# The first block's input products take x times the norm weight; the tokens' factors are applied where products leave their banks

### What does this kernel compute?

```python
xn = rms_norm(h, mix_norm_w[l])            # x * rsqrt(mean(x*x) + eps) * weight
proj = jnp.einsum('bsd,de->bse', xn, w_in[l])
q, f_logit, i_v, g, lru_x, lru_gate = jnp.split(proj, ...)      # 512 columns each
f = lb + (1.0 - lb) * jax.nn.sigmoid(f_logit)
log_f, k, v, qf = jnp.log(f), 1.0 - f, i_v, jax.nn.silu(q)
# hgrn2: chunks of 32 tokens; b = cumsum(log_f); scores from qf*exp(b) and k*exp(-b);
# a state per chunk; output normed, times silu(g)
# rglru: xc = conv(lru_x); gates from xc; h = scan(a, b_in); y = h * gelu(lru_gate)
mixed = jnp.concatenate([o_hg, o_lru], axis=-1)
h = h + jnp.einsum('bse,ed->bsd', mixed, w_out[l])
```

### What does the change do?

The sum of squares and its root no longer stand ahead of the products. ScalarE writes the high part of x times the norm weight straight from x (`scale=vc("mix", k)`), VectorE the rest in one instruction. Products f begin on these, and the sum of squares runs in the middle of the second bank of f. VectorE multiplies each finished bank by the tokens' factors (`scaled`), ScalarE's functions read the result from SBUF; v, which has tokens on the partitions, takes its factors as a scale for each partition in the copy out of its bank, from a small transpose. The forget gate f is finished on ScalarE in place of VectorE, and the factor 0.5 of the gelu moves into the product that gives y.

```diff
@@ -351,6 +351,7 @@
...
         rtok, ws = small[:, 0:1], small[:, 2:4]
+        rtok0 = small[:, 144:146]
         qry = [sq[:, 0:512], sq[:, 512:1024]]
@@ -392,10 +393,10 @@
...
         def sync(e):
+            e.dma_start(vv[:, :], vecs).then_inc(s_vec, 16)
             for i in range(4):
...
             e.dma_start(cs[:, 0:NFIRST], cst[:, 0:NFIRST]).then_inc(s_cst, 16)
-            e.dma_start(vv[:, :], vecs).then_inc(s_vec, 16)
             for u, src in enumerate(units):
@@ -439,7 +440,7 @@
...
-            def gemm(us, name, until, mid=None, fresh=None):
+            def gemm(us, name, until, mid=None, fresh=None, paced=None):
                 b = bank(until)
@@ -459,7 +460,7 @@
...
                     for k in range(KD):
-                        product(o, u, kc(k), k, hi_of, lo_of, k == 0, False)
+                        product(o, u, kc(k), k, hi_of, lo_of, k == 0, False, (paced, k) if paced and i == 0 else False)
                     e.wait_ge(*rest_of(u))
@@ -536,17 +537,22 @@
...
             keep_clock(10, hT[:, 0:128])
-            e.wait_ge(s_cst, 16)
-            sums("n0", (0, 8), (AN, ("n0", "ln")))
+            def first_sums():
+                e.wait_ge(s_cst, 16)
+                sums("n0", (0, 0), (AN, ("n0", "ln")))
+
+            gemm(U_f[0:2], ("f", 0), (VH, ("fx", 0)), paced="n0")
+            gemm(U_f[2:4], ("f", 1), (VH, ("fx", 1)), mid=first_sums)
             e.wait_ge(s_cst2, 16)
-
-
-            gemm(U_f[0:2], ("f", 0), (AH, ("sf", 0)), fresh="n0")
-            gemm(U_f[2:4], ("f", 1), (AH, ("sf", 1)))
-            gemm(U_qq[0:2], ("qq", 0), (VH, ("qs", 0)))
-            gemm(U_qq[2:4], ("qq", 1), (VH, ("qs", 1)))
-            gemm(U_lx[0:2], ("lx", 0), (AL, ("lx", 0)))
-            gemm(U_lx[2:4], ("lx", 1), (AL, ("lx", 1)))
+            gemm(U_qq[0:2], ("qq", 0), (VH, ("qx", 0)))
+            gemm(U_qq[2:4], ("qq", 1), (VH, ("qx", 1)))
+            gemm(U_lx[0:2], ("lx", 0), (VL, ("lx", 0)))
+            gemm(U_lx[2:4], ("lx", 1), (VL, ("lx", 1)))
+            b = where["rtok0"] = bank((AN, "rtok0"))
+            e.wait_ge(*AN.at(("n0", "rstd")))
+            for tile in range(2):
+                mm = e.matmul(pb[b][:, tile:tile + 1], rstd[:, tile * 128:tile * 128 + 128], c_("ident")[:, 0:1], start=True, stop=True)
+            mm.then_inc(*PN.up("rtok0"))
             e.wait_ge(*VH.at("ks"))
@@ -608,13 +614,13 @@
...
             for i in range(2):
-                gemm(U_lg[2 * i:2 * i + 2], ("lg", i), (AL, ("lg", i)), mid=lambda: (inter_step(2 * i), state_step(2 * i + 1)))
+                gemm(U_lg[2 * i:2 * i + 2], ("lg", i), (VL, ("lg", i)), mid=lambda: (inter_step(2 * i), state_step(2 * i + 1)))
                 inter_step(2 * i + 1)
                 state_step(2 * i + 2)
-            gemm(U_g[0:2], ("g", 0), (VH, ("gs", 0)), mid=lambda: (inter_step(4), state_step(5)))
+            gemm(U_g[0:2], ("g", 0), (VH, ("gx", 0)), mid=lambda: (inter_step(4), state_step(5)))
             inter_step(5)
             state_step(6)
-            gemm(U_g[2:4], ("g", 1), (VH, ("gs", 1)), mid=lambda: inter_step(6))
+            gemm(U_g[2:4], ("g", 1), (VH, ("gx", 1)), mid=lambda: inter_step(6))
             inter_step(7)
@@ -1056,18 +1062,22 @@
...
             e.preload_act_table_set(LNEXP)
+            first = la.fill(1)
+            e.wait_ge(s_vec, 16)
             for k in range(KD):
...
                     e.wait_ge(s_x[k // 2], 16)
+                e.activation(hi_of(k), hk(k), ACT.Copy, scale=vc("mix", k)).then_inc(*XHI.up(("n0", k)))
+                if k == 1:
+                    split(first[0:1])
+            split(first[1:2])
+            split(la.fill(2))
+            for k in range(KD):
                 square("n0", k)
+            split(la.fill(3))
             e.wait_ge(s_cst, 16)
-            e.wait_ge(s_vec, 16)
-            split(la.fill(1))
             root("n0")
             inv_root("n0")
-            x_hi("n0")
-            e.wait_ge(s_cst2, 16)
-            split(la.fill(3))
             e.wait_ge(*VH.at("e0"))
@@ -1079,17 +1089,21 @@
...
                 take(U_f[2 * i:2 * i + 2])
-                e.wait_ge(*USED.at(U_f[2 * i + 1]))
-                e.activation(half(sf, i), pb[where["f", i]][:, :], ACT.Sigmoid).then_inc(*AH.up(("sf", i)))
+                e.wait_ge(*VH.at(("fx", i)))
+                e.activation(half(sf, i), half(sf, i), ACT.Sigmoid).then_inc(*AH.up(("sf", i)))
+                if i == 0:
+                    e.wait_ge(*VH.at("oml"))
+                e.wait_ge(*AH.at(("sf", i)))
+                for h in (2 * i, 2 * i + 1):
+                    e.activation(one_(ff, h), one_(sf, h), ACT.Identity, scale=oml[:, h:h + 1], bias=lbd[:, h:h + 1]).then_inc(*AH.up(("ff", h)))
             for i in range(2):
                 take(U_qq[2 * i:2 * i + 2])
-                e.wait_ge(*USED.at(U_qq[2 * i + 1]))
-                e.activation(half(qs, i), pb[where["qq", i]][:, :], ACT.Sigmoid).then_inc(*AH.up(("qs", i)))
+                e.wait_ge(*VH.at(("qx", i)))
+                e.activation(half(qs, i), half(qdec, i), ACT.Sigmoid).then_inc(*AH.up(("qs", i)))
                 if i == 0:
...
             e.preload_act_table_set(LNEXP)
-            for h in range(4):
-                e.wait_ge(*VH.at(("ff", h)))
+            e.wait_ge(*AH.at(("ff", 3)))
             e.activation(lf, ff, ACT.Ln).then_inc(*AH.up("lf"))
@@ -1098,19 +1112,17 @@
...
                 take(U_lx[2 * i:2 * i + 2])
-                e.wait_ge(*USED.at(U_lx[2 * i + 1]))
-                if i == 0:
-                    e.wait_ge(*XHI.at(("n0", 7)))
-                    e.wait_ge(*XLO.at(("n0", 7)))
-                e.activation(half(lx, i), pb[where["lx", i]][:, :], ACT.Copy).then_inc(*AL.up(("lx", i)))
             for tile in range(2):
...
             take(U_i[0:2])
+            e.wait_ge(*PN.at("rtok0"))
+            e.activation(rtok0, pb[where["rtok0"]][:, 0:2], ACT.Copy).then_inc(*AN.up("rtok0"))
             take(U_i[2:4])
             e.wait_ge(*USED.at(U_i[3]))
+            e.wait_ge(*AN.at("rtok0"))
             for tile in range(2):
-                e.activation(half(vtok, tile), pb[where["v"][tile]][:, :], ACT.Copy).then_inc(*AH.up(("v", tile)))
+                e.activation(half(vtok, tile), pb[where["v"][tile]][:, :], ACT.Copy, scale=rtok0[:, tile:tile + 1]).then_inc(*AH.up(("v", tile)))
             e.preload_act_table_set(SIGM)
@@ -1129,10 +1141,6 @@
...
                 take(U_lg[2 * i:2 * i + 2])
-                e.wait_ge(*USED.at(U_lg[2 * i + 1]))
-                if i == 0:
-                    e.wait_ge(*AH.at("enb"))
-                e.activation(half(lg, i), pb[where["lg", i]][:, :], ACT.Copy).then_inc(*AL.up(("lg", i)))
                 e.wait_ge(*VL.at(("g3", i)))
@@ -1148,10 +1156,8 @@
...
                         e.activation(ah_of(k), one_(th_, k - 4), ACT.Copy).then_inc(*XHI.up(("wo", k)))
-                e.wait_ge(*USED.at(U_g[2 * i + 1]))
-                if i == 0:
-                    e.wait_ge(*VH.at("qd"))
-                e.activation(half(gs, i), pb[where["g", i]][:, :], ACT.Sigmoid).then_inc(*AH.up(("gs", i)))
+                e.wait_ge(*VH.at(("gx", i)))
+                e.activation(half(gs, i), half(lg, i), ACT.Sigmoid).then_inc(*AH.up(("gs", i)))
             e.preload_act_table_set(LNEXP)
@@ -1536,14 +1542,28 @@
...
+            def scaled(dst, bank_, st_, name):
+
+                rs = one_(rstd, 0).unsqueeze(1).broadcast_to([128, 2, T])
+                e.tensor_tensor(v3(dst, T), v3(pb[bank_][:, :], T), rs, MUL).then_inc(*st_.up(name))
+
+            first = la.fill(1)
+            e.wait_ge(s_vec, 16)
+            for k in range(KD):
+                if k % 2 == 0:
+                    e.wait_ge(s_x[k // 2], 16)
+                e.wait_ge(*XHI.at(("n0", k)))
+                e.scalar_tensor_tensor(out=lo_of(k), in0=hk(k), scalar=vc("mix", k), in1=hi_of(k).bitcast(F32), op0=MUL,
+                                       op1=SUB).then_inc(*XLO.up(("n0", k)))
+                if k == 1:
+                    split(first[0:1])
+            split(first[1:2])
+            split(la.fill(2))
             for k in range(KD - 1):
                 part("n0", k)
+            split(la.fill(3))
             e.wait_ge(s_cst, 16)
-            e.wait_ge(s_vec, 16)
-            split(la.fill(1))
-            normed("n0", lambda k: vc("mix", k), one_(rstd, 0))
             e.wait_ge(s_cst2, 16)
-            split(la.fill(3))
             e.wait_ge(s_pos, 16)
@@ -1567,15 +1587,6 @@
...
-            e.memset(scT, 0.0).then_inc(*VH.up("sc0"))
-            for i in range(2):
-                take(U_f[2 * i:2 * i + 2])
-                e.wait_ge(*AH.at(("sf", i)))
-                if i == 0:
-                    e.wait_ge(*VH.at("oml"))
-                for h in (2 * i, 2 * i + 1):
-                    e.tensor_scalar(one_(ff, h), one_(sf, h), oml[:, h:h + 1], lbd[:, h:h + 1], MUL, ADD).then_inc(*VH.up(("ff", h)))
-
             n = [0]
@@ -1583,6 +1594,10 @@
...
```

(58 more changed lines are left out.)

### What did one profiled run look like?

The page is one execution under the profiler, slowest core; times in us unless marked ns, Lnnn a source line. Parts: engine busy times, 40 slices in busy tenths (PEclk is TensorE's granted clock), DMA queues, the critical chain, the costliest instruction groups (busy, mean ns, idle before and its releaser), DMA issues.

```text
span 1135.5 us, 14403 instructions
## 1 busy us (share of the span) xinstructions
PE 1018.7 (90%) x5146; PEld 711.0 (63%) x5146; DVE 850.7 (75%) x1789; ACT 419.9 (37%) x839; POOL 289.9 (26%) x262
## 2 busy tenths in 40 slices
PE   7999999999999999999999998787867887767896
PEld 7999999999998877966655554233323333223342
DVE  6988699999867984686797776776776677677555
ACT  5646544445356654352322231221221122122121
POOL 0000000000000000144555544444444444445440
PEclk9999999999999999999999999989999999998999
DMA  9633479889828334599999999999999999999995
GB/s 358 223 136 106 149 256 360 329 302 334 308 77 326 138 112 154 224 381 421 422 420 420 422 420 421 422 421 421 421 422 422 421 422 421 422 421 422 420 422 215
DMA packets 68183, 378.61 MB, mean 333 GB/s; under 512 B 7568, under 2 KB 7952, under 8 KB 35600
## 3 DMA queue, kind: packets, MB, share of 16 engines
q0 software_dynamic: 37152, 268.45, 57.0%
q1 hardware_dynamic: 29808, 106.09, 25.4%
q10 hardware_dynamic: 1152, 3.15, 0.8%
HBM read 376.61 MB, written 1.05 MB: 333 GB/s over the span
## 4 chain that ended last, share of the span: by engine, by line
PE 51%; DMA 32%; DVE 11%; ACT 3%; issue 2%; SPq 0%; POOL 0%; DVEq 0%; ACTq 0%; POOLq 0%
DMA ring_sb<-in_peer,idsb 32%; PE pb L437 8%; PE pb L440 8%; PE pb L940 7%; PE pb L943 7%; PE pb L465 5%; DVE ring_lo L1484 2%; PE pb L894 2%; DVE ring_sb L2179 2%; PE pb L655 2%; PE pb L880 2%; PE pb L819 1%; PE pb L466 1%; PE pb L484 1%; PE pb L482 1%
## 5 line engine op out<-in xcount | busy, mean ns | idle before, releaser
L2179 DVE CUSTOM_DVE_ANT_0 ring_sb<-ring_sb,arena 128x1024 f32<-128x1024 f32 x138 | 168.8, 1224 | 73.5 <-DMA ring_sb<-in_peer,idsb 72.2
L940 PE MATMUL pb<-ring_sb,arena 128*128 128x512 f32 x276 | 153.5, 639 | 74.0 <-ACT arena L1418 74.0
L2280 POOL DMA_INDIRECT ring_sb<-in_peer,idsb x136 | 155.8, 1146 | 213.0 <-PE pb L943 190.2
L437 PE MATMUL pb<-xhi,whi 128*128 128x256 f32 x704 | 178.8, 289 | 2.9 <-DVE arena L1913 2.0
L2280 POOL DMA_INDIRECT arena<-in_peer,idsb x38 | 41.6, 1094 | 539.6 <-DVE idsb L2070 475.0
L440 PE MATMUL pb<-xlo,whi 128*128 128x256 f32 x704 | 175.8, 285 | 0.2
L1413 ACT ACTIVATE arena<-arena 128x4 f32<-128x4 f32 (+2 forms) x77 | 15.7, 205 | 432.2 <-DVE arena L2179 432.1
L1484 DVE TENSOR_TENSOR ring_lo<-ring_sb,whi 128x1024 fp32r<-128x1024 f32 x126 | 147.5, 1217 | 11.2 <-ACT whi L1004 11.1
L943 PE MATMUL pb<-ring_sb,arena 128*128 128x512 f32 x276 | 148.8, 622 | 0.0
L940 PEld LDWEIGHTS pb<-ring_sb,arena 128*128 128x128 f32 x276 | 52.0, 200 | 146.6 <-issue 145.5
L437 PEld LDWEIGHTS pb<-xhi,whi 128*128 128x128 f32 x704 | 134.7, 191 | 6.9 <-issue 3.2
(11 more groups left out here) (393 smaller groups left out, 1781.8 us busy)
## 6 DMA issues: line engine op xcount, KB each, us to landing
ring_sb<-in_ada SPq DMA_DIRECT2D x48, 512.0 KB, 5.5
ring_sb<-in_w_gu SPq DMA_DIRECT2D x44, 512.0 KB, 6.8
ring_sb<-in_w_in SPq DMA_DIRECT2D x38, 512.0 KB, 7.7
ring_sb<-in_w_down SPq DMA_DIRECT2D x22, 512.0 KB, 5.9
ring_sb<-in_w_out SPq DMA_DIRECT2D x16, 512.0 KB, 3.5
ring_sb<-in_w_q SPq DMA_DIRECT2D x8, 512.0 KB, 4.0
whi_rows<-in_w_q SPq DMA_DIRECT2D x6, 512.0 KB, 9.3
ring_sb<-in_peer,idsb POOLq DMA_INDIRECT x136, 27.2
```

The lines of the kernel that those rows point to most:

```text
L437: e.matmul(o, hi_w(u)[:, c], xh(k), start=start, stop=False, skip_group_check=skip)
L940: mm = e.matmul(pb[4 + 2 * tile][:, :], dgr[col % 8], o[:, 1024:1536], start=begin, stop=end)
L2179: e.tensor_tensor_reduce(o, o, h2t[tile], 1.0, 0.0, MUL, ADD, aa[:, col:col + 1]).then_inc(*VD.up(("dot", col)))
L2280: e.indirect_dma_start(rows_at[s], None, peer, bass.IndirectOffsetOnAxis(ap=idsb[:, col:col + 1], axis=0)).then_inc(s_row[s], 16)
```

### How fast was the old version?

| | |
|---|---|
| time, median of 3 | 1139.51 us (1138.46 to 1139.93) |
| the profiled execution: its time, its span | 1137.43 us, 1135.5 us |
| TensorE busy over the span | 1018.7 us (90%) |
| VectorE, ScalarE busy over the span | 850.7 us (75%), 419.9 us (37%) |
| TensorE busy 0:160 us | 152.25 us |
| VectorE busy 30:60 us, in three tens | 8.92, 9.97, 9.79 us |
| Sigmoid of one bank on ScalarE (L1087), 128x512 | 0.60 us |
| Ln over 128x1024 on ScalarE (L1093) | 1.06 us |
| split of a unit, ScalarE (L1004) and VectorE (L1484) | 1047 ns, 1217 ns mean |
| granted TensorE clock, 0:160 us | 1.00 in every stretch |

### What was expected?

TensorE was taken as the limit only after its first product, VectorE's queue as the next stop, before the transposes. With the early gain gone, 1.2 + 2.0 + 0.5 = 3.7 us slower gave 1143.2 us, range 1138.3 to 1147.0.

### What happened to the run time?

The kernel now needs 0.6% more time.

The changed kernel takes 1145.07 us (median of 6, 1144.25 to 1147.56) against 1138.99 us before (median of 6, 1137.73 to 1139.93): a ratio of 1.006, 95% interval 1.0049 to 1.007, so 6.1 us slower. The profiled execution is one of 1144.25 us with a span of 1142.4 us, 6.9 us above the span before.

A forecast was written before the change was run, and what follows sets the result against it.

The forecast's parts named there:

- TensorE's earlier start: At the kernel's start: first product near 8 us instead of 14.50, the four f units ending some 3.5 us earlier.
- The transposes: Before the scan: bank multiplication, Sigmoid, table load and Ln put scan at about 45, transposes at about 51.2 us; TensorE's gain gone.
- the 3 us of the forecast: VectorE's new idle time on the way to the scan: about 3 us.
- The products of v: Two lru_x multiplications (1.3 us) push the convolution's end from 63.63 past v's end at 64.81: 1.2 us lost.
- g: At the g products, two multiplications and a ScalarE round trip for the Sigmoid come in behind y: another 2 us lost.
- hand-overs: Behind the g exchange: up to half a microsecond lost, counted as 0.5 us.

### Why was the prediction right on the direction and low on the size?

The change makes the kernel 6.1 us slower (1145.07 us against 1138.99) because at two places it puts an exchange between VectorE and ScalarE (VectorE multiplies a bank, ScalarE takes the Sigmoid of it, the next step waits for that) directly in front of work that TensorE waits for. With the Ln of the forget gates moved ahead of the first exchange, and the second, at g, taken out (the tokens' factors on g left out with it), the kernel took 1139.35 us against 1138.09 before (ratio 1.0012, 1.0003 to 1.0022). The forecast was 1143.2 us, 3.7 us above the 1139.51 known then; the time fell inside the range of 1138.3 to 1147.0.

- **TensorE's earlier start.** Forecast: first product near 8 us in place of 14.50, the f units done 3.5 us earlier. It came at 11.57 us. Two things were overlooked: the ten warm-up products ahead of it stayed in the program, and they take 4.51 us from the landing of x; and x landed at 7.31 in place of 5.38 us, with the small load of vectors now ahead of it. TensorE reached its wait for the transposes' input at about 48.0 us, 2 us earlier than before, and then stood 4.67 us for VectorE in place of 0.55. With 4 warm-up products in place of 10 TensorE began 2.36 us earlier still, and neither the transposes (0.13 us later) nor the time (1146.61 us) gained. But TensorE arrived at the wait only 0.2 us sooner there, so a larger lead was not tried.
- **The transposes.** Forecast: the gain is lost here, since the Ln now stands behind a bank multiplication, a Sigmoid and a table load; cumulative sum at 45 and transposes at 51.2 us. This was right in kind, and 1.2 and 1.5 us short: 46.18 and 52.66, against 44.10 and 50.57 before. VectorE stood 3.07 us, about the 3 us of the forecast. With Ln ahead of the Sigmoid, and VectorE's work the same, the cumulative sum began at 42.99 and the transposes at 49.57 us, so order and not VectorE's load was the cause. The table load itself is 1.28 us, and Sigmoid's end to Ln's start is 1.32 us. The Trainium skill ("ScalarE: Activation LUTs", What ACT_TABLE_LOAD costs) gives 1283 ns for the load, which this trace shows, and a drain that brings a switch to 2.66 us, which it does not; the measurement decides.
- **The products of v.** Forecast: 1.2 us, since two bank multiplications for lru_x push the convolution's end past the end of v. The size was met by luck and the mechanism was wrong. The size did not follow either: 63.63 + 1.3 is 0.1 us past 64.81, and 0.7 us with the transposes' own 0.6. The convolution was done by 67.18, before TensorE ended v (copied at 68.04). What moved v is its start, 4.19 us behind the start of the transposes in place of 3.00 (56.85 against 53.57 us). Two things ended together there. After TensorE's stand the transposes and scores ran at the lower clock (1.97 and 2.46 us in place of 1.09 and 2.02; granted 0.83). And one of v's two banks was free only at 56.61 us. With constant products in the stand the transposes and scores ran at full clock, yet v still began at 56.97 us, 0.1 us after VectorE had emptied the first lru_x bank, and the kernel took 1144.99 us. By the program the small transpose of the tokens' factors takes one more bank of the ring, so v comes onto that bank, where before it took the two of q. No run gave v another bank, so the bank's part is read from traces and the program, not shown by an edit.
- **g.** Forecast: 2.0 us for two multiplications and a round trip behind y (the recurrence's output times its gate), and 0.5 in hand-overs. Measured: 2.44 us at the first product that reads the rest of y (5.68 late, where the gelu products ended 3.24 late). With Sigmoid and product straight from the bank again (factors on g left out), y to that product took 6.67 us, as before, in place of 9.00, and the kernel 1142.59 us.
- **The clock: the term that was missing.** TensorE stood 3.1 us in two waits at g, and the products from there to the Ln of the recurrent output's norm then took 5.21 us in place of 4.21; the granted clock was 0.91 at 100 to 120 us, where it was 1.00 before. With the Ln of the forget gates moved ahead alone that part took 6.69 us, so the edit that brought everything before it 3.2 us forward lowered the time to 1143.24 us only. With the same Ln ahead and constant products in the stand at g, the clock stayed at 1.00 and the time was 1141.48 us. The Trainium skill ("TensorE: Matmul & The Clock Gate", Part 1) states that hardware gates TensorE's clock by how busy it has lately been. These traces agree: over the same stretch the clock was 0.83 with the stand empty and 1.00 with it filled.

So at the norm's Ln the profiled execution is 2.09 (transposes) + 1.15 (from them to the end of the gelu products) + 2.44 (g) + 1.00 (clock) = 6.68 us late, against the forecast's sum of 1.2 + 2.0 + 0.5 = 3.7. The step that failed is that sum: it held no term for the transposes' own lateness (0.6 us by its own numbers, 2.09 measured), and none for the clock (1.00). Why the cumulative sum began 1.2 us later than forecast stays open.

### What carries over to other kernels?

To move a factor from ahead of a product to behind it takes one chain off the start, but turns every reader of the product into a reader of one more engine's output. Before counting what the start gains, look at the next point where TensorE already waits, and at what will stand directly in front of it: in this kernel an operation that needed nothing new (the Ln) was made late only by its place behind one that did. Count also which bank of a ring each product takes and who empties it: by the program, one small product more in the ring put v onto a bank that VectorE freed late (56.61 us). And count a wait of TensorE as longer than it is, for the products behind it may run at the lower clock, as they did here after stands of 1.6 to 4.7 us.

### What did the runs show of the hardware?

- How much runs slow after a stand differed between kernels with nearly the same stand. After 1.63 us of waiting the eight transposes took 1.09 us with the Ln moved ahead; after 1.58 us they took 1.97 us when g's hand-over was put back as well. The products at g up to the norm's Ln took 5.21 us in the changed kernel and 6.69 us with the Ln moved ahead, both after stands of 1.47 and 1.63 us. A saving ahead of such a place can be eaten by it, as 1.5 us were here. The Trainium skill ("TensorE: Matmul & The Clock Gate", Part 1) states that the number of slow products at a kernel's start varies between runs of the same kernel. No run here shows two executions of one kernel; the ten warm-up products took 3.85 us in one kernel here and 4.51 to 4.64 us in the others that have ten.
- With 72 KB of vectors ahead of x in the same queue, the first quarter of x landed 6.09 us after its issue and at 7.3 us; without it at 5.4 us. No run changed that alone, so what the small load costs is not shown.
- The granted clock reads 1.00 from the start of the span, yet the first 20 product instructions took 4.51 us (0.23 us each), where 40 of the same size took 4.71 us (0.12 us each) when they filled the wait before the transposes. For the first microseconds the spacing of the products tells the rate, not that column.
